# A wait for landed rows before every eighth gather, the gather loop written out, and the top-k in 18 parts

## The diff under test

GpSimd no longer copies a group's ids into a small staging buffer: each gather takes its column of `ids`. The loop over pieces on GpSimd is written out. Before every eighth gather GpSimd waits for the v gather that was issued third to last. The top-k of a piece is cut into 18 parts, one between products; a group's weights are taken after the next group's second product (first, in one place). The residual and norms of tile 0 are spread over one piece.

```diff
-            def piece(n, k, first=False, last=False):
-                for b in range(GPP):
-                    more = not (last and b == GPP - 1)
-                    if more:
-                        if b == GPP - 1:
-                            pool.wait_ge(ids_ready, k + 2)
-                        stage_ids(idu[:, (b + 1) % 2, :], n + b + 1)
-                    stage_ids(idv[:, b % 2, :], n + b)
...
+                i = n * GROUP + s
+                gather(urow[:, s, :], peer_u[0], ids[:, i:i + 1], u_landed[s])
...
+            def piece(k):
+                for n in range(k * GPP, (k + 1) * GPP):
+                    ahead = n + 1
+                    if ahead < NG and ahead % GPP == 0:
+                        pool.wait_ge(ids_ready, ahead // GPP + 1)
                     for s in range(GROUP):
+                        if s % (GROUP // 2) == 0 and n * GROUP + s >= 2:
+                            back = n * GROUP + s - 2
+                            pool.wait_ge(v_landed[back % GROUP], 16 * (back // GROUP + 1))
+                        if ahead < NG:
+                            u_rows(ahead, s)
+                        v_rows(n, s)
...
-            with pool.Fori(1, PIECES - 1) as k:
-                chain.loop(k - 1, 2 * GPP)
-                piece(k * GPP, k)
-                chain.end_loop(PIECES - 2)
-            piece(NG - GPP, PIECES - 1, last=True)
+            for k in range(PIECES):
+                piece(k)
...
-                    peer_group(k * GPP + b, b % 2, t)
-                    for step in steps.get(b, []) if next_piece else []:
...
-                        step(k + 1)
+                    n = k * GPP + b
+                    for s in range(GROUP):
+                        product(n, b % 2, s, t)
+                        if s == (0 if first and b == 1 else 1) and not (first and b == 0):
+                            weights(n - 1, (b + 1) % 2)
+                        if next_piece:
+                            i = b * GROUP + s - (GROUP if first else 0)
...
+                            if 0 <= i < 16:
+                                choose(k + 1, i)
+                            if i == (15 if first else 16):
+                                choose(k + 1, 16)
+                            elif i == 20:
+                                choose(k + 1, 17)
+                        if finish is not None and s in (5, 7):
+                            finish(b, s)
...
-            piece(half, 1, True)
-            after_peer(0)
-            layer_norm(0, 0, None, NT + 2)
+            piece(half, 1, True, finish=finish_tile_0)
```

More of the change, by code:

```diff
@@ L493, in program @@
         w8 = small[:, 144:160].rearrange("p (b s) -> p b s", b=2)
-        idu = small[:, 160:176].bitcast(U32).rearrange("p (b s) -> p b s", b=2)
-        idv = small[:, 176:192].bitcast(U32).rearrange("p (b s) -> p b s", b=2)
         decay = small[:, 192:200].rearrange("p (a c) -> p a c", a=2)
@@ L712, in gather, with u_rows @@
                 pool.indirect_dma_start(dst, None, table, bass.IndirectOffsetOnAxis(index, 0)).then_inc(landed, 16)
[L714 to L719, removed]
+            def u_rows(n, s, first=False):
                 if not first:
@@ L721, in u_rows, with v_rows @@
                     pool.wait_ge(u_free, (n - 1) * GROUP + s + 1)
-                gather(urow[:, s, :], peer_u[0], idu[:, b, s:s + 1], u_landed[s])
-            def v_rows(n, s, b, first=False):
-                if not first:
+                i = n * GROUP + s
+                gather(urow[:, s, :], peer_u[0], ids[:, i:i + 1], u_landed[s])
+            def v_rows(n, s):
+                if n > 0:
                     pool.wait_ge(v_free, (n - 1) * GROUP + s + 1)
-                gather(vgat[:, s, :], peer_v[0], idv[:, b, s:s + 1], v_landed[s])
@@ L729, in piece @@
-            def piece(n, k, first=False, last=False):
-                for b in range(GPP):
-                    more = not (last and b == GPP - 1)
-                    if more:
-                        if b == GPP - 1:
-                            pool.wait_ge(ids_ready, k + 2)
-                        stage_ids(idu[:, (b + 1) % 2, :], n + b + 1)
-                    stage_ids(idv[:, b % 2, :], n + b)
-                    for s in range(GROUP):
[L739 to L743, removed]
+                elif s % (GROUP // 2) == 0:
+                    await_full(pool, ("pq", 2 + s // (GROUP // 2), 1))
@@ new lines, in v_rows @@
+                i = n * GROUP + s
+                gather(vgat[:, s, :], peer_v[0], ids[:, i:i + 1], v_landed[s])
+            def piece(k):
[3 more added lines that the diff above has]
+                        pool.wait_ge(ids_ready, ahead // GPP + 1)
+                    for s in range(GROUP):
+                        if s % (GROUP // 2) == 0 and n * GROUP + s >= 2:
[4 more added lines that the diff above has]
+                        v_rows(n, s)
@@ L765, in _ @@
             pool.wait_ge(ids_ready, 1)
-            stage_ids(idu[:, 0, :], 0)
             for s in range(GROUP):
@@ L772, in _ @@
                     await_full(pool, ("pq", 1, 1))
-                u_rows(0, s, 0, first=True)
-            piece(0, 0, first=True)
-            with pool.Fori(1, PIECES - 1) as k:
-                chain.loop(k - 1, 2 * GPP)
-                piece(k * GPP, k)
-                chain.end_loop(PIECES - 2)
-            piece(NG - GPP, PIECES - 1, last=True)
+                u_rows(0, s, first=True)
+            for k in range(PIECES):
+                piece(k)
             inverse_rms(5, (ss[:, 1:2], rstd[:, 1:2], D))
@@ L949, in _, with piece @@
                     free(act.activation(scores[:, 4 * t + g, :, :].rearrange("p a b -> p (a b)"), pb[:, :], ACT.Copy), job)
-            def piece(k, first=False, last=False):
+            def piece(k, first=False, last=False, finish=False):
                 for b in range(GPP):
@@ L954, in piece @@
                         peer_group(k * GPP + b, b % 2, first and b < 2)
-                    if b == (2 if first else 1) and not last:
+                    if finish and b == 1:
+                        norm_after(0)
+                    if finish and b == 2:
+                        act.wait_ge(x_ready, NT + 2)
+                        rms([xrow[:, 0, :]], D, [4])
+                    if b == (1 if first else 0) and not last:
                         exponentials_of_gates(k + 1)
@@ L969, in _ @@
                 piece(k)
[L970 to L974, removed]
+            piece(PIECES // NT, finish=True)
             with act.Fori(PIECES // NT + 1, PIECES - 1) as k:
@@ L1725, in steps_done, with choose @@
                     wait_alone(dve)
-            def top16(units):
+            halves = [(one_piece[:, j, :], top_v[:, j // 2, j % 2, :], top_i[:, j // 2, j % 2, :]) for j in range(4)]
+            pairs = [(cand[:, h, :], best_v[:, h, :], best_j[:, h, :]) for h in range(2)]
+            hit_rows = [P, 4, TOPK, TOPK]
+            def choose(k, part):
                 steps_done()
[L1729 to L1772, removed]
-                here = bass.ds(k * 2 * TOPK, 2 * TOPK)
[L1774 to L1782, removed]
@@ new lines, in choose @@
+                units = halves if part < 6 else pairs
+                here = bass.ds(k * 2 * TOPK, 2 * TOPK)
+                if part == 0:
+                    chain.step(dve.tensor_copy(one_piece.rearrange("p a b -> p (a b)"),
+                                               scores[:, bass.ds(k, 1), :, :].rearrange("p o a b -> p (o a b)")))
+                elif part == 6:
+                    chain.step(dve.tensor_tensor(cand.rearrange("p h (a b) -> p h a b", a=TOPK),
+                                                 bc(top_v[:, :, 0, :].unsqueeze(3), 2, TOPK, TOPK),
+                                                 bc(top_v[:, :, 1, :].unsqueeze(2), 2, TOPK, TOPK), ALU.add))
+                elif part in (1, 7):
+                    for src, v, i in units:
+                        chain.step(dve.max(v[:, 0:8], src))
+                elif part in (2, 8):
+                    for src, v, i in units:
+                        chain.step(dve.max_index(i[:, 0:8], v[:, 0:8], src))
+                elif part in (3, 9):
+                    for src, v, i in units:
+                        chain.step(dve.match_replace(src, v[:, 0:8], src, -3.0e38))
+                elif part in (4, 10):
+                    for src, v, i in units:
+                        chain.step(dve.max(v[:, 8:16], src))
+                elif part in (5, 11):
+                    for src, v, i in units:
+                        chain.step(dve.max_index(i[:, 8:16], v[:, 8:16], src))
+                elif part == 12:
+                    chain.step(dve.tensor_scalar(best_ab[:, :, 0, :], best_j, 4, None, ALU.logical_shift_right))
+                    chain.step(dve.tensor_scalar(best_ab[:, :, 1, :], best_j, 15, None, ALU.bitwise_and))
+                    chain.step(dve.tensor_tensor(shifted, best_v, bc(best_v[:, :, 0:1], 2, TOPK), ALU.subtract))
```

(71 more changed lines are left out.)

## What the kernel has to compute

```python
q = (hf @ wq).reshape(T, PEER_HEADS, 2, PEER_DKEY // 2)
sc = jnp.einsum('thpd,pnd->thpn', q, subkeys, preferred_element_type=jnp.float32)
top_v, top_i = lax.top_k(sc, PEER_TOPK)
cand_v = (top_v[:, :, 0, :, None] + top_v[:, :, 1, None, :]).reshape(T, PEER_HEADS, -1)
cand_id = (top_i[:, :, 0, :, None] * PEER_NKEYS + top_i[:, :, 1, None, :]).reshape(T, PEER_HEADS, -1)
best_v, best_j = lax.top_k(cand_v, PEER_TOPK)
ids = jnp.take_along_axis(cand_id, best_j, axis=-1)
gates = jax.nn.softmax(best_v, axis=-1)
...
ub = jnp.take(u_tab, ib, axis=0)
a = jnp.einsum('td,ted->te', xb, ub, preferred_element_type=jnp.float32)
w = gb * jax.nn.gelu(a, approximate=False)
vb = jnp.take(v_tab, ib, axis=0)
return jnp.einsum('te,ted->td', w.astype(vb.dtype), vb)
```

## Where the time went without the edit

| | |
|---|---|
| Time, median of three | 1316.33 us |
| Profiled execution: time, span | 1326.08 us, 1324.2 us |
| TensorE busy | 1067.8 us (81%) |
| VectorE busy | 641.1 us (48%) |
| GpSimd busy | 547.1 us (41%) |
| ScalarE busy | 271.6 us (21%) |
| GpSimd's gathers of v, of u | 245.0 us (x256), 242.0 us (x256) |
| DMA queue of GpSimd | 276.39 MB, 55.8% of the 16 engines' span |
| Chain that ended last: TensorE, issue, GpSimd, DMA, VectorE | 39%, 20%, 13%, 9%, 8% |

### Its profile

How to read it: one execution, slowest core, us unless ns; L and a number is a source line. 1 busy time by engine, 2 the same in 40 slices (tenths; PEclk the granted TensorE clock), 3 DMA queues, 4 the chain that set the end, 5 groups by cost and what they waited for, 6 DMA issues and landing times.

```text
span 1324.2 us, 11906 instructions
## 1 busy us (share of the span) xinstructions
PE 1067.8 (81%) x3339; PEld 549.1 (41%) x3339; DVE 641.1 (48%) x1463; ACT 271.6 (21%) x741; POOL 547.1 (41%) x653
## 2 busy tenths in 40 slices
PE   2899998899666867767876776767679999999998
PEld 2758665784222222222322222222224645464463
DVE  3534565546656566565475575565442043202430
ACT  3013231121202011110112311020102263116130
POOL 1400001066766766766676766667662001000000
PEclk9999999999999998999989998999998999999879
DMA  9985554389999999999999999999999534034200
GB/s 347 296 301 192 183 188 152 134 311 371 357 355 368 368 346 365 395 327 360 399 350 336 376 371 348 357 385 363 348 371 352 186 127 149 3 109 141 107 0 32
DMA packets 121589, 361.66 MB, mean 273 GB/s; under 512 B 13416, under 2 KB 16240, under 8 KB 121424
## 3 DMA queue, kind: packets, MB, share of 16 engines
q0 software_dynamic: 76000, 276.39, 55.8%
q1 hardware_dynamic: 42768, 82.97, 17.6%
q10 hardware_dynamic: 2784, 1.88, 0.5%
HBM read 360.15 MB, written 1.05 MB: 273 GB/s over the span
## 4 chain that ended last, share of the span: by engine, by line
PE 39%; issue 20%; POOL 13%; DMA 9%; DVE 8%; ACT 6%; another core or an unknown queue 3%; POOLq 1%; DVEq 0%; ACTq 0%
PE bank L1140 14%; POOL wring L712 13%; PE bank L1150 8%; DMA wring<-in_peer_v,small 4%; PE bank L1331 4%; DMA wring<-in_peer_u,small 4%; PE bank L1131 3%; DVE wring L1809 3%; PE bank L1197 2%; PE bank L1211 1%; DVE R L1572 1%; DMA xrow<-in_x 1%; PE bank L1234 1%; PE bank L1485 1%
## 5 line engine op out<-in xcount | busy, mean ns | idle before, releaser
L1331 PE MATMUL bank<-wring,hT 128*128 128x512 f32 x1024 | 517.7, 638 | 195.9 <-DMA wring<-in_peer_v,small 120.3
L1331 PEld LDWEIGHTS bank<-wring,hT 128*128 128x128 f32 x1024 | 186.0, 198 | 527.2 <-issue 500.7
L1809 DVE CUSTOM_DVE_ANT_0 wring<-wring,bank 128x1024 f32<-128x1024 f32 x256 | 305.4, 1219 | 201.6 <-DMA wring<-in_peer_u,small 176.1
L712 POOL DMA_INDIRECT wring<-in_peer_v,small x256 | 245.0, 957 | 138.3 <-issue 68.0
L712 POOL DMA_INDIRECT wring<-in_peer_u,small x256 | 242.0, 945 | 98.8 <-issue 80.4
L1140 PE MATMUL bank<-wring,hT 128*128 128x512 f32 (+1 forms) x448 | 196.5, 597 | 0.0
L750 POOL TENSOR_SCALAR small<-small 128x2 f32<-128x2 f32 (+3 forms) x16 | 3.1, 193 | 379.5 <-ACTq L822 218.6
L1140 PEld LDWEIGHTS bank<-wring,hT 128*128 128x128 f32 x448 | 85.5, 193 | 102.9 <-issue 102.9
L928 ACT ACTIVATE small<-small 128x8 f32<-128x8 f32 x32 | 6.7, 209 | 545.2 <-issue 322.6
L1150 PE MATMUL bank<-hT,wring 128*128 128x256 f32 x448 | 102.6, 389 | 2.1 <-issue 1.2
L1150 PEld LDWEIGHTS bank<-hT,wring 128*128 128x128 f32 x448 | 86.5, 195 | 17.1 <-issue 5.2
(11 more groups left out here) (251 smaller groups left out, 892.7 us busy)
## 6 DMA issues: line engine op xcount, KB each, us to landing
wring<-in_w_in SPq DMA_DIRECT2D x14, 2048.0 KB, 9.0
wring<-in_ada_w SPq DMA_DIRECT2D x8, 2048.0 KB, 11.0
wring<-in_w_out SPq DMA_DIRECT2D x6, 2048.0 KB, 11.1
wring<-in_ada_w SPq DMA_DIRECT2D x8, 1024.0 KB, 16.2
wring<-in_peer_wq SPq DMA_DIRECT2D x4, 2048.0 KB, 12.1
wring<-in_peer_u,small POOLq DMA_INDIRECT x256
wring<-in_peer_v,small POOLq DMA_INDIRECT x256
wring<-in_w_in SPq DMA_DIRECT2D x2, 1792.0 KB, 13.1
```

What stands on the lines that cost most here:

```text
L712: pool.indirect_dma_start(dst, None, table, bass.IndirectOffsetOnAxis(index, 0)).then_inc(landed, 16)
L1331: last = pe.matmul(pb[half][:, :], diag[:, b * GROUP + s, :], vgat[:, s, half * 512:(half + 1) * 512], start=False, stop=False, skip_group ...
L1809: dve.tensor_tensor_reduce(urow[:, s, :], urow[:, s, :], h_psum(t), 1.0, 0.0, ALU.mult, ALU.add, a8[:, b, s:s + 1]).then_inc(u_free, 1)
```

## Measured

The edit cost 9.1% of the run time.

The changed kernel took 1436.72 us (median, 1433.98 to 1447.59) beside 1317.88 us for the kernel before in the same runs: a ratio of 1.0911, with an interval of 1.0879 to 1.0944. It is slower by about 119 us.

A forecast was written before the change was run, and what follows sets the result against it. GpSimd and the DMA engines were taken to bound the gather stage almost equally: 635 gathers + 45 waits + 30 stops = 710 us, from 731; with 5 us each for top-k and norm, it predicted 1290 us, range 1255 to 1324.

The forecast's parts named there:

- the price of a wait: Added GpSimd waits in the gather stage: 0.5 to 0.9 us each with a shortened queue, 64 waits, about 45 us.
- GpSimd's time for the 512 gathers: Gather stage: 0.94 us a gather plus 0.30 us to the next, 1.24 us each, 635 us for 512.
- the landing time of a gather: From a gather's issue to landed rows: 4.25 us when the queue has just been emptied, 5.83 us in steady flow.
- The awaited gather's age: At each added wait, the awaited gather began three issues, 3.7 us, before.
- the periodic stops: GpSimd's stops of about 4 us every 32 gathers, 60 us: expected to overlap with the waits and halve to 30 us.
- the prediction's sum: Gather stage: 635 + 45 + 30 = 710 us where it was 731, so 21 us less.
- the id copies: Between groups on GpSimd: a gap of 1.44 us in place of 0.30 us, 32 times, about 36 us, removed.
- The 5 us for the top-k and the spread norm of tile 0: Top-k in 18 parts keeps products closer to landing rows; tile 0's norm no longer in a block: 5 us each.
- The prediction's own counter-case: Gather stage: waits keep the long latency, 2.1 us 64 times, 135 us; stops vanish; 770 us, kernel about 1,355 us; chance 0.15.

## Afterwards

### Why the prediction was wrong

**The main cause.** The wait before every eighth gather made the kernel slower. Put alone into the kernel before it gave a ratio of 1.0935; the rest of the change without it gave 1.0006. Each wait adds 3.5 us to GpSimd's ordinary gap of 0.30 us, 63 times, 218 us, and three other pauses bring this to 224 us. They take the place of pauses that the kernel had anyway, 62 us of stops and 36 us of id copies, so the stage should grow by 126 us; the kernel took 119 us more.

**The step that failed: the price of a wait.** The prediction added up GpSimd's time for the 512 gathers, 635 us, and its pauses, and gave each wait 0.5 to 0.9 us, 45 us in all. It took the landing time of a gather as 4.25 us, read from the first gather after an emptied queue, and supposed that a shortened queue would keep it there. That figure holds for the first gather only. In the changed kernel the u gathers of one block reached their products after 4.3, 5.3, 6.4 and 6.4 us: GpSimd issues every 1.24 us, while the transfers, just restarted, move 253 to 335 GB/s, which at 512 KB is 1.6 to 2.1 us a gather. The awaited gather is the sixth of the eight between two waits. It landed 6.23 and 6.50 us after its issue began at the two waits that were followed, and the next issue began 0.8 us after that: 7.2 us, less three issues of 1.24 us, is the 3.5 us. The awaited gather's age was right; its landing time was read from the wrong place in the block, some 2 us too short, and the 0.8 us from landing to issue was put at nothing. With this term corrected, and the periodic stops at the 6 us of other pauses that are left, the prediction's sum holds: 635, 218 and 6 us are 859 us, and from its first to its last gather the stage took 860.7 us.

**What the wait does to the transfers.** By the time GpSimd goes on, little is left under way: the gathers issued less the 4 KB packets already moved came to 0.5 to 0.8 of a gather at most restarts of the changed kernel, though two gathers had been issued after the awaited one. So the queue runs short before the next rows can flow: around one wait the transfers moved 380 GB/s, then 174 as GpSimd restarted. Eight gathers of 512 KB in 13.4 us are 313 GB/s; the DMA view has 312 in the mean, against 364 before. In the Trainium skill, the page "DMA: Bandwidth & Descriptors", section "Anatomy of one DMA — SWDGE (gpsimd) path", puts most of a fixed cost of about 2 us between the last byte and the semaphore. The trace agrees in kind, with a smaller figure: at the two waits that were followed, 0.7 of a gather behind the awaited one had moved when its landing was told, which is an estimated 0.9 us after its own last packet if packets move in the order of issue.

**It is the depth and not the waiting.** With the same waits, each for the v gather one further back so that two more gathers may be under way, the kernel took 1325.2 us, a ratio of 0.9999; 47 of the 63 still held GpSimd, but for 30 us in all. Half as many waits at the old depth gave a ratio of 1.016. So neither the semaphores nor the restart of GpSimd by themselves carry the loss.

**The copies: a saving that was given back.** The prediction counted 36 us for the id copies as GpSimd's own time and took it off. With the copies, the loop and the long top-k steps gone and no waits, the kernel stayed at 1.0006 of the time before: the stops, 62 us before, grew to 109 us, and the transfers kept nearly the same rate, 358 beside 364 GB/s. GpSimd spent less time between gathers and stopped longer. The sum of GpSimd's instructions described the stage before, but it was no list of savings. Why the stops grew is not shown: no run took the copies out alone, so the longer stops may also come from the top-k's parts or the later weights, though not as waits for a buffer, except for about 15 us at the start of the stage.

**The rest.** That the periodic stops would shrink once fewer gathers are under way was right; with waits for all but the last two gathers, at either spacing, they are gone altogether. The 5 us for the top-k and the spread norm of tile 0 do not show: whatever they bring lies inside the noise of the kernel without waits. The prediction's own counter-case, slower with a chance of 0.15, had the mechanism, waits that meet the long landing time, but priced it at 2.1 us a wait (1,355 us), with 5.83 us for the landing and nothing for the 0.8 us from landing to the next issue.

### What to carry to other kernels

Before you throttle a queue, read the landing time of the very transfer that will be awaited, in the state that the throttle makes, and add the time from landing to the next issue; here the first transfer after a pause was the fastest one. A wait for a landed transfer drains more than its count says (0.5 to 0.8 of a gather was left here, not two), so leave enough later transfers to cover that lag. And where an issuing engine and the transfers run at nearly the same pace, time taken off the issuer can come back as longer stops.

### What the runs showed of the hardware

- GpSimd stops by itself in a run of gathers. Before the change some 4 us came about every 32 gathers, in part as two shorter ones, and without copies or waits 4 to 7 us mostly every 20 to 28. By the packet count most begin with 3 to 4 gathers under way, and those of 3.4 us or more end with less than one. They disappear when the program itself waits at least every sixteenth gather for all but the last two. After the first 75 us of the stage all but one of 46, before the change and with the rest of it but no waits, are not a wait for a buffer, since the buffer had come free before the stop began. What makes them is open: the releaser that the trace names changes from stop to stop, and no run isolated it.
- A queue that was run short does not come back at full rate. After a stop of the kernel before the transfers moved 161, 310, 343 and 395 GB/s in four stretches of 4 us, then 382 and 384, and 413 to 417 from 640 us on, though GpSimd issued at its usual pace but for one id copy; the changed kernel spends most of its time in that first part. Why a short queue is slower, with a DMA share of 0.92 to 0.97 where the rate was 310 to 343 GB/s, was not tried. The first four stretches:

```profile
616.00:620.00 4.00, 3.49 (x9) 1.22 (x7) 3.62 (x8) 0.00 (x0) 2.63 (x3) 1.00 0.54 161
620.00:624.00 4.00, 1.98 (x4) 0.68 (x4) 3.40 (x7) 0.00 (x0) 2.99 (x4) 1.00 0.92 310
624.00:628.00 4.00, 1.98 (x4) 0.68 (x4) 1.76 (x4) 0.00 (x0) 2.43 (x5) 1.00 0.94 343
628.00:632.00 4.00, 3.32 (x7) 1.35 (x8) 1.42 (x4) 0.99 (x4) 3.08 (x4) 1.00 1.02 395
```
